# State-space stage of a hybrid decoder step: products with three multiplications, float32 memory keys and values between the blocks, tokens fetched by row index

**Trace summary.** The page is one execution under the profiler, slowest core; times in us unless marked ns, Lnnn a source line. Parts: engine busy times, 40 slices in busy tenths (PEclk is TensorE's granted clock), DMA queues, the critical chain, the costliest instruction groups (busy, mean ns, idle before and its releaser), DMA issues.

```text
span 1106.6 us, 16244 instructions; the slowest of 8 cores (1068.6 to 1106.6 us)
## 1 busy us (share of the span) xinstructions
PE 942.8 (85%) x6579; PEld 883.4 (80%) x6579; DVE 704.9 (64%) x1138; ACT 458.9 (41%) x694; POOL 190.4 (17%) x109
## 2 busy tenths in 40 slices
PE   4628286779999978999999999998999897577998
PEld 4628286669999957999999999998998575367998
DVE  6999999967564652754555443457663624637995
ACT  4315143235565432433333332344343434438774
POOL 2573757510000200200000000000000421410000
PEclk9759598888888878988888899998999669689999
DMA  9313052256554301333344355456344408526992
GB/s 275 106 40 112 7 114 39 39 94 196 174 174 157 115 1 58 120 115 114 116 127 132 121 143 171 134 159 213 123 153 152 164 1 277 218 83 240 323 319 115
DMA packets 31433, 153.11 MB, mean 138 GB/s; under 512 B 3956, under 2 KB 12900, under 8 KB 15136
## 3 DMA queue, kind: packets, MB, share of 16 engines
q1 hardware_dynamic: 29296, 141.38, 40.9%
q0 software_dynamic: 1680, 10.44, 3.1%
q10 hardware_dynamic: 384, 0.26, 0.1%
HBM read 145.29 MB, written 2.59 MB: 134 GB/s over the span
## 4 chain that ended last, share of the span: by engine, by line
PE 66%; DVE 25%; ACT 5%; issue 3%; DMA 1%; POOL 0%; DVEq 0%; ACTq 0%; SPq 0%
PE ps L492 18%; PE ps L494 17%; PE ps L493 17%; DVE arena L718 12%; DVE round L473 3%; PE ps L1925 3%; ACT round L467 2%; PE ps L1554 2%; PE ps L1145 1%; PE ps L1465 1%; PE ps L2305 1%; DVE arena L981 1%; DVE arena L724 1%; DMA arena<-in_memT 1%; DVE arena L611 1%
## 5 line engine op out<-in xcount | busy, mean ns | idle before, releaser
L492 PE MATMUL ps<-round,round 128*128 128x356 f32 (+5 forms) x1496 | 484.5, 324 | 54.6 <-DVE arena L1002 20.9
L493 PE MATMUL ps<-round,round 128*128 128x356 f32 (+5 forms) x1496 | 477.0, 319 | 0.0
L494 PE MATMUL ps<-round,round 128*128 128x356 f32 (+5 forms) x1496 | 476.5, 319 | 0.0
L492 PEld LDWEIGHTS ps<-round,round 128*128 128x128 f32 (+3 forms) x1496 | 291.5, 195 | 65.8 <-DVE arena L1002 21.2
L473 DVE TENSOR_TENSOR round<-arena,round 128x2048 fp32r<-128x2048 f32 (+1 forms) x109 | 248.9, 2286 | 118.2 <-ACT round L467 117.7
L493 PEld LDWEIGHTS ps<-round,round 128*128 128x128 f32 (+3 forms) x1496 | 291.6, 195 | 3.4 <-issue 0.3
L494 PEld LDWEIGHTS ps<-round,round 128*128 128x128 f32 (+3 forms) x1496 | 291.4, 195 | 2.8 <-issue 0.5
L467 ACT ACTIVATE round<-arena 128x2048 fp32r<-128x2048 f32 (+1 forms) x124 | 233.0, 1881 | 124.0 <-PE ps L494 111.4
L718 DVE TENSOR_TENSOR arena<-arena 128x32 f32<-128x32 f32 (+9 forms) x222 | 153.8, 714 | 22.2 <-ACT arena L1364 9.1
L480 POOL TENSOR_TENSOR round<-arena,round 128x2048 fp32r<-128x2048 f32 x15 | 68.3, 4555 | 152.9 <-ACT round L467 111.5
L1848 DVE TENSOR_TENSOR arena<-ps,rstd 128x356 f32<-128x356 f32 x22 | 11.6, 528 | 78.5 <-PE ps L494 78.5
(11 more groups left out here) (301 smaller groups left out, 1012.8 us busy)
## 6 DMA issues: line engine op xcount, KB each, us to landing
arena<-in_wstream SPq DMA_DIRECT2D x116, 1024.0 KB, 6.2
arena<-in_wstream SPq DMA_DIRECT2D x8, 768.0 KB, 7.2
arena<-arena SPq DMA_DIRECT2D x64, 64.0 KB, 2.7
arena<-in_xu SPq DMA_DIRECT2D x1, 2112.0 KB, 19.0
arena<-in_memT SPq DMA_DIRECT2D x2, 1024.0 KB, 7.4
arena<-in_ckT POOLq DMA_DIRECT2D x2, 1024.0 KB, 9.9
arena<-in_cv POOLq DMA_DIRECT2D x2, 1024.0 KB, 15.4
arena<-in_skT POOLq DMA_DIRECT2D x1, 1792.0 KB, 10.5
```

The lines of the kernel that those rows point to most:

```text
L492: t.matmul(out, hi1, hi2, start=start, stop=False)
L493: t.matmul(out, hi1, lo2, start=False, stop=False)
L494: return t.matmul(out, lo1, hi2, start=False, stop=stop)
```

**Starting point.**

| what | before |
|---|---|
| median time of 3 executions | 1081.64 us (1077.97 to 1092.7) |
| span of the profiled execution, slowest core | 1106.6 us (the eight: 1068.6 to 1106.6) |
| TensorE, VectorE, ScalarE, GpSimd busy | 85%, 64%, 41%, 17% |
| 75 to 200 us: VectorE busy of each 25 us | 22.59, 24.45, 24.49, 24.60, 24.38 us |
| the same, TensorE | 18.12, 12.59, 16.50, 15.46, 18.79 us |
| the same, GpSimd | 5.33, 20.37, 6.34, 23.47, 17.52 us |
| 275 to 350 us: TensorE busy of each 25 us | 25.00, 24.13, 25.00 us |
| granted TensorE clock there | 0.81 of full speed |

**Computes.**

```python
# state-space layer: 64 groups of 16 channels, 64 complex states each
bur = jnp.einsum('blgc,gpc->blgp', ug, bbr)
bui = jnp.einsum('blgc,gpc->blgp', ug, bbi)
# h[t] = a * h[t-1] + bu[t], complex, over 512 tokens (and 4 of a sample from its old state)
yc = (jnp.einsum('blgp,gcp->blgc', hr, c_re) - jnp.einsum('blgp,gcp->blgc', hi, c_im))
y = yc.reshape(bt, L, D_MODEL) + d_skip * uf
g = jax.nn.gelu(y)
out = g * jax.nn.sigmoid(g @ w_glu + b_glu)

def mem_kv(mem, g_in, w_kv, k_g):          # once for each of the two layers
    kv = (rms_norm(mem, g_in) @ w_kv).reshape(bt, N_MEM, 2, MEM_HEADS, MEM_HEAD_DIM)
    return rms_norm(kv[:, :, 0], k_g), kv[:, :, 1]
```

**Modification.**

- The complex products of the input and output matrices take three multiplications of real numbers and two additions or subtractions in place of four and two, and both run on VectorE in one pass for each block (`v_qb`, `v_ca`); ScalarE copies the parts for power 0. GpSimd keeps the skip term, now added to the taps after ScalarE has copied them.
- The rotation table is built by VectorE from its middle for half of its entries, and ScalarE mirrors the other half.
- The memory's key and value units aren't split: `pe_kv` multiplies float32 by float32. Six are taken before the block loop, one behind each block (the last two of layer 0, the first two of layer 1), six after the GLU. The keys' scaling moves from VectorE to ScalarE and, for the stored ones, GpSimd.
- The outputs of each block go to a buffer in HBM; GpSimd gathers the core's tokens from it by row index, and TensorE transposes them behind the last block. The 0/1 products go.
- Three slots for the weights in this stage in place of two; other buffers move to make room.

```diff
+KV_PRE, KV_EARLY = 6, 2
 def unit_list():
     u = [("kv", 0, j) for j in range(8)]
+    u += [("kv", 1, j) for j in range(KV_EARLY)]
     u += [("glu", j) for j in range(4)]
-    u += [("kv", 1, j) for j in range(8)]
+    u += [("kv", 1, j) for j in range(KV_EARLY, 8)]
...
-            if 1 <= j <= 4:
-                item("mkT", l, j - 1)
+            if 2 <= j <= 5:
+                item("mkT", l, j - 2)
...
         for k in range(NB):
+            plan_four("Y", k, (0, 1))
             if k + 1 < NB:
                 plan_four("Q", k + 1)
-            plan_four("Y", k, (0, 1))
+            plan_four("Y", k, (2, 3))
             if k + 1 < NB:
                 plan_four("W", k + 1)
-            plan_four("Y", k, (2, 3))
-            if k + 1 < NB:
                 plan_four("K", k + 1)
-            for f in range(2):
-                for i in range(2):
-                    item("yT", k, f, i)
+            plan_kv(*KV_ORDER[KV_PRE + k])
+        for m in range(KT):
+            item("yT", m)
...
         def pe_kv(pe, l, j):
             t = nc.tensor
             n = UNO[("kv", l, j)]
             b = fill(pe, ("kv", l, j))
-            await_split(pe, n)
-            hi, lo = w_hi(n), w_lo(n)
-            pe.wait_ge(S("mt_lo"), KT * (l + 1))
+            landed_unit(pe, n)
+            w = raw(n)
+            pe.wait_ge(S("mt_ready"), KT * (l + 1))
             for c in range(2):
                 cs = slice(P * c, P * c + P)
                 for k in range(KT):
-                    ins = three(b[:, 256 * c:256 * c + 256], mem_hi[l][:, k, cs], mem_lo[l][:, k, cs], hi[:, k], lo[:, k],
-                                k == 0, k == KT - 1)
+                    ins = t.matmul(b[:, 256 * c:256 * c + 256], mt[:, k, cs], w[:, k], start=(k == 0), stop=(k == KT - 1))
...
-            for c in range(2):
-                L.did(nc.vector.scalar_tensor_tensor(out=kout[l][:, c], in0=kraw[l][:, c], scalar=st[:, 4 + c:5 + c],
-                                                     in1=mkg0[:, MD * l:MD * l + MD], op0=ALU.mult, op1=ALU.mult),
-                      "mk_ready" if c else None)
...
-        def v_rotations(L, j0, j1):
-            if j0 == 0:
-                L.settle()
-                L.did(nc.vector.memset(Rr[:, :, 0:1], 1.0))
-                L.did(nc.vector.memset(Ri[:, :, 0:1], 0.0))
-            for j in range(j0, j1):
+        def v_rotations(L):
+            h = NC // 2
+            L.settle()
+            L.did(nc.vector.memset(Rr[:, :, h:h + 1], 1.0))
+            L.did(nc.vector.memset(Ri[:, :, h:h + 1], 0.0))
+            for j in range(5):
                 k = 1 << j
                 w = tA[:, 0:k * GP].rearrange("p (g n) -> p g n", g=GP)
                 w2 = tB[:, 0:k * GP].rearrange("p (g n) -> p g n", g=GP)
-                L.cmul(Rr[:, :, k:2 * k], Ri[:, :, k:2 * k], Rr[:, :, 0:k], Ri[:, :, 0:k],
+                L.cmul(Rr[:, :, h + k:h + 2 * k], Ri[:, :, h + k:h + 2 * k], Rr[:, :, h:h + k], Ri[:, :, h:h + k],
                        cs_.unsqueeze(2).to_broadcast([P, GP, k]), sn.unsqueeze(2).to_broadcast([P, GP, k]), w, w2)
-                if j < 5:
-                    square_rotation(L)
+                square_rotation(L)
+            L.settle()
+            L.did(nc.vector.memset(st[:, 42:43], 0.0), "half_turned")
+        def a_mirror(L):
+            s = nc.scalar
+            h = NC // 2
+            L.e.wait_ge(S("half_turned"), 1)
+            L.did(s.activation(Rr[:, :, 1:h], Rr[:, :, NC - 1:h:-1], ACT.Copy))
+            L.did(s.activation(Ri[:, :, 1:h], Ri[:, :, NC - 1:h:-1], ACT.Copy, scale=-1.0))
+            L.did(s.activation(Rr[:, :, 0], cs_, ACT.Copy))
+            L.did(s.activation(Ri[:, :, 0], sn, ACT.Copy, scale=-1.0), "mirrored")
...
-        def pool_qb(L, k):
...
+        def a_qb(L, k):
+            gs = slice(BG * k, BG * k + BG)
             if k == 0:
                 L.e.wait_ge(S("bbar_ready"), 1)
             else:
-                landed(L.e, ("Q", k - 1, 3))
+                await_full(L.e, ("Q", k - 1, 3))
+            L.did(nc.scalar.activation(QBr[:, :, CH - 1], Bb[:, 0, gs], ACT.Copy))
+            L.did(nc.scalar.activation(QBi[:, :, CH - 1], Bb[:, 1, gs], ACT.Copy), "qb_last")
+        def v_qb(L, k):
+            gs = slice(BG * k, BG * k + BG)
+            n = CH - 1
+            shape = [P, BG, n, GC]
+            ar, a_sum, a_dif = [x[:, n:0:-1, gs].rearrange("p t g -> p g t").unsqueeze(3).to_broadcast(shape)
+                                for x in (apw[:, 0], aS, aD)]
+            br, bi, b_sum = [x[:, gs].unsqueeze(2).to_broadcast(shape) for x in (Bb[:, 0], Bb[:, 1], Bs)]
+            w, w2 = [x[:, 0:BG * n * GC].rearrange("p (g t c) -> p g t c", g=BG, t=n) for x in (tA, tB)]
+            qr, qi = QBr[:, :, 0:n], QBi[:, :, 0:n]
+            if k > 0:
+                await_full(L.e, ("Q", k - 1, 3))
+            L.tt(qi, ar, b_sum, ALU.mult)
+            L.tt(w, bi, a_sum, ALU.mult, dep=False)
+            L.tt(w2, br, a_dif, ALU.mult, dep=False)
+            L.tt(qr, qi, w, ALU.subtract)
+            L.tt(qi, qi, w2, ALU.subtract, sem="qb_ready")
...
+        def pool_skip(L, k):
+            if k == 0:
+                L.e.wait_ge(S("dd_ready"), 2)
+            for h in range(2):
+                q = half_of[h]
                 L.settle()
...
+                L.did(nc.gpsimd.tensor_tensor(skip[h], ident[q, q].unsqueeze(1).to_broadcast([GC, 8, GC]),
+                                              Dd[q, 16 * k + 8 * h:16 * k + 8 * h + 8].unsqueeze(2).to_broadcast([GC, 8, GC]),
+                                              ALU.mult))
+            for h in range(2):
+                now = Kp[h][:, :, 7 * GC:8 * GC]
+                landed(L.e, ("K", k, 2 * h))
+                landed(L.e, ("K", k, 2 * h + 1))
                 L.settle()
...
+                L.did(nc.gpsimd.tensor_tensor(now, now, skip[h], ALU.add), "taps_ready")
...
+        def v_ca(L, k):
+            gs = slice(BG * k, BG * k + BG)
+            shape = [P, BG, CH, GC]
+            ar, a_sum, a_dif = [x[:, 1:9, gs].rearrange("p t g -> p g t").unsqueeze(3).to_broadcast(shape)
+                                for x in (apw[:, 0], aS, aD)]
+            cr, ci, c_sum = [x[:, gs].unsqueeze(2).to_broadcast(shape) for x in (Ct[:, 0], Ct[:, 1], Cs)]
+            w, w2 = [x.rearrange("p (g t c) -> p g t c", g=BG, t=CH) for x in (tA, tB)]
+            o0, o1 = [x[:, :, 1:9] for x in CA[k % 2]]
+            if k == 0:
+                await_full(L.e, ("mss", 0))
+            elif k == 1:
+                L.e.wait_ge(S("mt_ready"), KT)
+            if k >= 2:
+                await_full(L.e, ("Y", k - 2, 3))
+            L.settle()
+            L.tt(o1, ar, c_sum, ALU.mult, dep=False)
+            L.tt(w, ci, a_sum, ALU.mult, dep=False)
+            L.tt(w2, cr, a_dif, ALU.mult, dep=False)
+            L.tt(o0, o1, w, ALU.subtract)
+            L.tt(o1, w2, o1, ALU.subtract, sem="ca_ready")
...
-            taps(0)
-            taps(1)
...
+            if f:
+                for i in range(4):
+                    landed(L.e, ("Y", k, i))
+                L.e.dma_start(y_rows[k].rearrange("(n s) c -> n (s c)", s=CH), yb[0:NY].rearrange("p s n -> p (s n)")) \
+                  .then_inc(S("y_out"), 16)
+        def pool_gather(L, k):
             if k == 0:
...
+                landed(L.e, ("idx",))
+            L.e.wait_ge(S("y_out"), 16 * (k + 1))
+            L.settle()
+            for i, (c0, w) in enumerate(TILES):
+                L.e.indirect_dma_start(y_tok[i][0:w, 256 * k:256 * k + 256], None, y_rows[k],
+                                       bass.IndirectOffsetOnAxis(token_at[0:w, i:i + 1], 0)).then_inc(S("y_in"), 16)
+            L.e.wait_ge(S("y_in"), 16 * 3 * (k + 1))
+        def pe_yT(pe):
+            for m in range(KT):
+                if m % 2 == 0:
+                    pe.wait_ge(S("y_in"), 16 * 3 * (m // 2 + 1))
+                b = fill(pe, ("yT", m))
+                for i, (c0, w) in enumerate(TILES):
+                    ins = nc.tensor.transpose(b[:, c0:c0 + w], y_tok[i][0:w, P * m:P * m + P], ident[0:w, 0:w])
+                filled(("yT", m), ins)
...
-        def pe_yT(pe, k):
...
+            pool_key(L, 0, 1)
+            pool_key(L, 0, 2)
+            pool_skip(L, 0)
+            pool_key(L, 0, 3)
             for k in range(NB):
-                pool_qb(L, k)
-                if k >= 2:
-                    pool_yb(L, k - 2)
-                pool_skip(L, k)
-                if k == 0:
-                    pool_split(L, 4)
-                    pool_split(L, 6)
-            pool_yb(L, NB - 2)
-            store_values(pool, 0)
-            await_full(pool, ("glu", KT - 1))
-            pool.wait_ge(S("x_glu"), KT)
+                if k + 1 < NB:
+                    pool_skip(L, k + 1)
+                pool_gather(L, k)
+                if k == 2:
+                    store_values(pool, 0)
...
             v_step(L)
-            v_mem(L, 0)
-            v_split(L, 0)
```

(122 more changed lines are left out.)

460 lines of the change are left out of this document (197 added, 263 removed).

**Outcome.** Faster: a run takes 4.6% less time than it did.

| what | before | after |
|---|---|---|
| median time | 1086.98 us (1077.97 to 1092.7, 4 executions) | 1033.88 us (1031.32 to 1044.67, 4 executions) |
| ratio after to before | | 0.9538, 95% interval 0.9434 to 0.9642 |
| span of the profiled execution | 1106.6 us | 1032.2 us |
| TensorE, VectorE, ScalarE, GpSimd busy | 85%, 64%, 41%, 17% | 90%, 58%, 43%, 10% |
| first scan, last scan (slowest core) | 137.0, 233.3 us | 85.3, 178.8 us |

The last line isn't the change's: none of it lies there.

What follows compares the result with a forecast made beforehand. VectorE was taken to set the pace to 250 us. A GLU start 29 us earlier plus 10 us behind it made 39, of which 37 were kept: 1045 us, 1015 to 1070 eight times in ten.

Steps and rivals of the forecast that it cites:

- VectorE slowed while GpSimd computes: Rotations' last doubling: 1,024 elements took 2.1 us against 1.25 for 1,056; moving GpSimd's products away should speed what stays.
- First scan at 98 us: Start of the first block's scan: expected at 98 us, against 137 before, as work leaves VectorE.
- memory's split: Before the first scan: splitting the memory leaves VectorE, 4 us.
- key scaling: Before the first scan: scaling the keys leaves VectorE, 7 us.
- last doubling: Before the first scan: the rotations' last doubling, six operations of 2.1 us, leaves VectorE.
- 31 us a block, TensorE and VectorE waiting for each other: Block rounds: VectorE about 25 us, TensorE 26, each waiting for the other; 31 us a block, 93 for three.
- The last outputs at 199 us: End of the four blocks: last outputs at 199 us against 240 before.
- forecast at 7.8 us: TensorE's float32 key and value unit: sixteen products of 256 columns in about 7.8 us, near 7.2 before.
- 27 us from the last outputs to the GLU, start near 226: Output products, last unit, store and gather through HBM, transposes add 27 us; GLU starts near 226 instead of 255.
- Two units fewer save 14 us, less 4: Behind the GLU's start: two key and value units fewer save 14 us, less 4 for the slower ones.

**Why the prediction came out as it did.**

The forecast was 1045 us (1015 to 1070) and faster with a chance of 0.77; measured were 1033.88 us and a ratio of 0.9538 (0.9434 to 0.9642). Direction and range held, with one term clearly too small, one right only in its sum, and the gain behind the GLU's start too large. Stage times below are of core 7, whose granted clock was 0.95 or more between the GLU's first gate and the first score product ("the scores"), unless the slowest core is named; a scan's time is its start, and a round is the time from one block's scan to the next.

**The main cause.** VectorE set the time up to the last block's outputs, and the change takes work and hindrance from it. Two parts make nearly all of the gain up to the first score product, as kernels with each of them alone show. Taking the memory's keys and values in float32, unsplit, brought the first scan from 137.2 to 117.6 us; computing both complex products on VectorE with three multiplications, and none on GpSimd, brought it to 119.5 and cut each round from 31.2 to 27.5 us (a new order of TensorE's work within a round came with it and wasn't run by itself). With both, the first score product of the memory attention came at 328.8 us instead of 371.2; with the whole change at 327.2. Of these 44 us the products' part alone gives 27.5, the float32 units alone 13.1. For the time of the slowest core this isn't enough: the kernel with both parts took 1083.45 us (1070.23 to 1125.71), half of its cores at a granted clock of 0.81 to 0.82 before the scores, and that with the products' part alone 1067.74. What in the rest of the change brings it to 1033.88 wasn't isolated.

**"VectorE slowed while GpSimd computes."** Held, and it is worth more than was counted. VectorE's operations of 512 elements with both operands in SBUF took 1.21 us on average before and 0.71 after. With the input matrices of three blocks given back to GpSimd in the changed kernel they took 1.05 us, and those that read PSUM stayed at 0.42. VectorE was busy for 8 us more in the three rounds though 16.5 us of its work had left, and TensorE waited for it 8 to 9 us in each. This is why VectorE could take over GpSimd's products and be done sooner.

**"First scan at 98 us."** This is the step that was mis-sized: it came at 85.3 us on the slowest core, 52 us earlier than before instead of 39. The sum priced what leaves VectorE (splits, memory's split, key scaling, last doubling: 36.6 us) and what is added (5.5), which is 31 us; the other 8 of the 39 have no term, and the relief of all that stays has no number. VectorE's busy time up to the first scan fell by 59 us, from 123.3 to 64.3. Some 18 of them, an estimate from three groups that stay, are relief that the sum didn't count: 16 operations of 512 elements from 1.28 to 0.69 us, 12 of 128 elements from 0.66 to 0.32, 14 small ones from 0.50 to 0.18. Nor is the scan's start VectorE's any more: it waited there 5.75 us for TensorE. The two main parts together gave 37.6 us; the other parts another 19, of which 12 are VectorE's busy time.

**"31 us a block, TensorE and VectorE waiting for each other."** The mechanism held in part and the sum by luck. The three intervals sum to 93.5 us on the slowest core, 31.2 each. Two took 28 us: TensorE was busy 28.0 and 26.8 us in them, and the chain of waits lay on VectorE for 18.5 and on TensorE for 9.3, so the two are level, at 28 and not 31. One took 37.6, with a hole of 9 us in TensorE while ScalarE waited 8.85 us for the memory's reload, which no term had. Before the first block TensorE alone is the limit: the chain stays on it from 11.8 us on, through units of 8.4 to 9.8 us. The last outputs at 199 us are 8 more than 98 and 93; those 8 had no term either, and from the last scan to them it took 8.4. Its float32 unit was forecast at 7.8 us; it took 8.7 in the rounds, at granted clocks of about 0.8, and 6.9 at 1.00 behind the GLU. The Trainium skill, "FP8 and Floating Point Precision", section "TensorE Precision Notes", says that true float32 takes four passes through the array. The trace agrees: 16 products of 256 columns in 6.91 us at 2.4 GHz are 4.05 cycles a column.

**"27 us from the last outputs to the GLU, start near 226."** On the slowest core the last output products began at 187 us (forecast 199) and the GLU at 217.0 (forecast 226), 30 us later; 10.4 of them are the wait for the gather. Behind that wait the granted clock was 0.50, so that the GLU's first gate took 1.8 us longer than before on this core. The GLU thus started 38.3 us earlier instead of 29.

**"Two units fewer save 14 us, less 4."** From the GLU's first gate to the scores the kernel before needed 111.5 us at a granted clock of 1.00, the changed one 107.2 at 0.95, and 104.2 at 1.00 on its slowest core: 4 to 7 us saved instead of 10. A rounded unit took 5.7 to 6.0 us at 1.00 and not the 7.2 of the forecast, which was read at 0.81 and holds a turn of keys. So, by an estimate from these rows, two units fewer save about 12 us and not 14, and six slower ones of 6.9 us cost about 6 and not 4. The early units weren't free either: with them put back behind the GLU the kernel took 1042.24 us, and the scores came 5.9 us later, not 14, as the GLU's first gate came 6.1 us earlier.

**What the sum left out** is the clock. A float32 unit takes 6.9 us at a granted clock of 1.00 and 8.4 at 0.81, a unit of three rounded products 5.7 to 6.0 and 6.4 to 6.7. With float32 units alone, the 117.8 us from gate to scores became 137.8 on a core at 0.81, where the kernel before needed 111.5 and 123.0, and the kernel's median wasn't faster than before (ratio 1.0038, 0.9913 to 1.0164), in spite of a GLU that started 20 us earlier. In the profile of the whole change no core was below 0.96 from 225 us to the scores. That six float32 units stand there and not eight doesn't decide it: with all eight of layer 1 put back behind the GLU no core was below 0.99 there in either of two profiles. What decides it stays open. How much of the 53 us between the medians is due to that better clock stays open: the two profiles differ by 19 us behind the scores, where the change touches nothing.

**What to carry to other kernels.**

Where VectorE is the limit and GpSimd helps it, look at VectorE's own durations: nearly the same size at two different lengths, 1.25 and 2.10 us here, says that the help may cost more than it gives (16.5 us of work given to GpSimd left VectorE 8 us busier here). Price the moved work at the undisturbed length, and then price all that stays as well. Price every wait that the change brings in too, the gather's and that for the row numbers here. When the limit is lifted, ask at once which engine is next and what its work costs at the clock that it is granted under that load; and when work is moved between stages, check the queue of the engine that issues the loads, since one load that waits holds up all that stands behind it.

**What the runs showed of the hardware that was not expected.**

- The lower clock costs the two kinds of unit differently. Rounded products of 256 columns started 0.120 us apart at a granted clock of 1.00 and 0.133 at 0.81, 11% more; a float32 unit took 6.91 and 8.40 us, 22% more.
- VectorE's operations with two operands in SBUF took up to 1.85 times as long beside GpSimd's (504 elements 1.26 against 0.68 us, 1,024 elements 2.10 against 1.26), those with one in PSUM none more (0.41 to 0.42 us).
- A gather of 356 rows of 1 KB each in three indirect transfers kept TensorE waiting for 10.4 us at the end of the stage, although its source, the last store, is only 520 KB a block. In that time the core's DMA engines were busy for 93% and moved 303 GB/s, about 3.2 MB, so other transfers ran beside it; whether these held it up wasn't tried.
- After that wait TensorE's granted clock was 0.50 for the next 4.5 us, where it was 1.00 in the kernel before, which has no such wait.
